# A two-layer decoder step on one core: the order of one engine's DMA issues in the expert stage

## The edit

GpSimd's loop is rewritten. The gather of block 1 is issued ahead of the loop, and inside it the gather of block `i+2` stands between the scatter of half 0 and the scatter of half 1 of block `i`; it waits for the transposes of block `i+1` (`tr_full`), now ahead of the copy of its indices. The wait for the landing of half 0's scatter and its `yb_open0` stand behind that gather. The last two blocks are written out behind the loop, each with both scatters first and then both landing waits. For this the number of blocks minus two is also kept (`quads_i[1]`, one more VectorE instruction per layer), and the scatter indices of the two halves have columns of their own. TensorE, ScalarE and SyncE have the same instructions in the same order.

```diff
             def gather(i):
+                counted(pool, Q["tr_full"], i)
                 pool.tensor_copy(gidx, tab[:, bass.ds(i, 1), 0]).then_inc(Q["gidx_set"], 1)
                 counted(pool, Q["gidx_set"], i)
-                counted(pool, Q["tr_full"], i)
                 pool.indirect_dma_start(out=xg, ...)
-            def scatter(i):
...
+            def scatter(i, hf):
+                pool.tensor_copy(sidx[:, 2 * hf:2 * hf + 2], tabq[:, 2 * hf:2 * hf + 2, bass.ds(i, 1), 1]).then_inc(Q["sidx_set"], 1)
+                counted(pool, Q["sidx_set"], i * 2 + (hf + 1))
+                counted(pool, Q[f"yd_done{hf}"], i + 2)
+                for a2 in range(2):
+                    pool.indirect_dma_start(out=y_quarters[l], ...).then_inc(Q[f"y_out{hf}"], 16)
+            def reopen(i, hf):
+                counted(pool, Q[f"y_out{hf}"], i * 32 + 32)
+                pool.sem_inc(Q[f"yb_open{hf}"], 1)
...
-            last = last_quad(pool, l)
-            with pool.Fori(0, last) as i:
-                gather(i + 1)
-                scatter(i)
-            scatter(last)
+            pool.wait_ge(S["plan_ready"], l + 1)
+            before_last = pool.value_load(quads_i[0:1, 1:2], ...)
+            gather(1)
+            with pool.Fori(0, before_last) as i:
+                scatter(i, 0)
+                gather(i + 2)
+                reopen(i, 0)
+                scatter(i, 1)
+                reopen(i, 1)
+            for i in (before_last, before_last + 1):
+                for hf in range(2):
+                    scatter(i, hf)
+                for hf in range(2):
+                    reopen(i, hf)
...
-            dve.tensor_scalar(quads_i[:, :], r1[:, 11, 1:2], -1.0, None, ALU.add).then_inc(S["plan_ready"], 1)
+            dve.tensor_scalar(quads_i[:, 1:2], r1[:, 11, 1:2], -2.0, None, ALU.add)
+            dve.tensor_scalar(quads_i[:, 0:1], r1[:, 11, 1:2], -1.0, None, ALU.add).then_inc(S["plan_ready"], 1)
```

More of the change, by code:

```diff
@@ L189, in build @@
         slot_i = sb("slot_i", [3, 2], I32)
-        quads_i = sb("quads_i", [1], I32)
+        quads_i = sb("quads_i", [2], I32)
         slot_pages = sb("slot_pages", [DEC_B * PAGES], I32)
@@ L221, in build @@
                   ("tab", MAX_QUADS * 4), ("tabq", 4 * MAX_QUADS * 4), ("pln", PLN_W), ("ptmp", MAX_CHUNKS * 8), ("ch", 3 * N_EXP),
-                  ("sidx", 2), ("gidx", 1), ("done", N_EXP), ("experts", MAX_QUADS), ("yy", 3 * 2 * D),
+                  ("sidx", 4), ("gidx", 1), ("done", N_EXP), ("experts", MAX_QUADS), ("yy", 3 * 2 * D),
                   ("lngb", 2048))
@@ L637, in gather @@
             def gather(i):
+                counted(pool, Q["tr_full"], i)
                 pool.tensor_copy(gidx, tab[:, bass.ds(i, 1), 0]).then_inc(Q["gidx_set"], 1)
                 counted(pool, Q["gidx_set"], i)
-                counted(pool, Q["tr_full"], i)
                 pool.indirect_dma_start(out=xg, out_offset=None, in_=x_rows[l],
                                         in_offset=bass.IndirectOffsetOnAxis(ap=gidx, axis=0)).then_inc(Q["xg_in"], 16)
-            def scatter(i):
-                pool.tensor_copy(sidx, tabq[:, 0:2, bass.ds(i, 1), 1]).then_inc(Q["sidx_set"], 1)
-                counted(pool, Q["sidx_set"], i * 2 + 1)
-                counted(pool, Q["yd_done0"], i + 2)
+            def scatter(i, hf):
+                pool.tensor_copy(sidx[:, 2 * hf:2 * hf + 2], tabq[:, 2 * hf:2 * hf + 2, bass.ds(i, 1), 1]).then_inc(Q["sidx_set"], 1)
+                counted(pool, Q["sidx_set"], i * 2 + (hf + 1))
+                counted(pool, Q[f"yd_done{hf}"], i + 2)
@@ L650, in scatter @@
                 for a2 in range(2):
                     pool.indirect_dma_start(
[L652 to L664, removed]
+                        out=y_quarters[l], out_offset=bass.IndirectOffsetOnAxis(ap=sidx[:, 2 * hf + a2:2 * hf + a2 + 1], axis=0),
@@ L666, in experts_pool @@
+                        in_=yb[:, hf, a2, :], in_offset=None, bounds_check=8 * TOK - 1, oob_is_err=False).then_inc(Q[f"y_out{hf}"], 16)
+            def reopen(i, hf):
+                counted(pool, Q[f"y_out{hf}"], i * 32 + 32)
+                pool.sem_inc(Q[f"yb_open{hf}"], 1)
             pool.sem_inc(Q["yb_open0"], 1)
             pool.sem_inc(Q["yb_open1"], 1)
-            last = last_quad(pool, l)
-            with pool.Fori(0, last) as i:
-                gather(i + 1)
-                scatter(i)
@@ L672, in experts_pool @@
-            scatter(last)
+            pool.wait_ge(S["plan_ready"], l + 1)
+            before_last = pool.value_load(quads_i[0:1, 1:2], min_val=2 * TOK // P - 2, max_val=MAX_QUADS - 2)
+            gather(1)
[10 more added lines that the diff above has]
+                    reopen(i, hf)
```

## What the kernel has to compute

```
g_idx = argmax over 4 groups of (sum of the top-2 scores in the group)
e_idx = the top-2 experts inside that group          # 2 of 16 experts per token
for e in range(16):
    hid = silu(xt @ wg[e]) * (xt @ wu[e])            # 1024 -> 512
    y   = y + gates[:, e] * (hid @ wd[e])            # 512 -> 1024
x <- LN(alpha * x + y)
```

## The kernel as it stood

| what | us |
|---|---|
| median of 3 runs | 1482.84 (1480.04 to 1492.35) |
| the profiled execution's own time | 1478.08 |
| span of the profiled execution | 1476.2 |
| expert stage of layer 0, first transposes to first read-back | 319.2 to 634.8 |
| expert stage of layer 1, the same | 1144.1 to 1447.5 |
| mean granted TensorE clock | 0.836 of full |

### Profiler output for the unedited kernel

One profiled execution on the slowest core, in us unless ns is written; L12 is line 12 of the kernel. 1 busy time (PEld: TensorE's weight loads), 2 busy tenths in 40 slices (PEclk: granted clock), 3 DMA queues, 4 the chain that ended last, 5 costly groups with the idle time before them and its releaser, 6 DMA issues.

```text
span 1476.2 us, 21318 instructions
## 1 busy us (share of the span) xinstructions
PE 1083.2 (73%) x8508; PEld 609.3 (41%) x8509; DVE 413.3 (28%) x847; ACT 152.2 (10%) x313; POOL 236.1 (16%) x356
## 2 busy tenths in 40 slices
PE   5994667735677676729999999998992654677670
PEld 4533443423344444415454554644442332444440
DVE  0598443520011010052332433324134000001005
ACT  1103232100000000011101111011000000000000
POOL 1393100030111111100202111020002010111110
PEclk9996667758788888859999999998995788788885
DMA  9502350628998859671563626544033697985863
GB/s 344 208 0 87 114 240 32 252 83 344 418 422 335 345 220 363 247 244 57 184 211 133 205 95 213 185 149 178 26 141 147 243 407 299 419 346 224 356 252 109
DMA packets 81195, 327.70 MB, mean 222 GB/s; under 512 B 7107, under 2 KB 16415, under 8 KB 72805
## 3 DMA queue, kind: packets, MB, share of 16 engines
q1 hardware_dynamic: 59469, 259.70, 45.1%
q0 software_dynamic: 16048, 50.69, 10.2%
q10 hardware_dynamic: 5616, 16.42, 3.2%
HBM read 297.20 MB, written 32.59 MB: 223 GB/s over the span
## 4 chain that ended last, share of the span: by engine, by line
PE 55%; DMA 22%; DVE 13%; issue 5%; POOL 3%; ACT 2%; SPq 1%; POOLq 0%; ACTq 0%; DVEq 0%
PE ps L1647 11%; PE ps L1569 11%; DMA scratch<-x_rows,scratch 8%; DMA ring<-in_w_e_up_dram 7%; DVE scratch L1304 5%; PE ps L1594 4%; DMA y_quarters<-scratch 4%; PE ps L1966 4%; PE ps L1866 4%; PE ps L1893 3%; PE ps L1685 2%; PE ps L1879 2%; PE ps L1831 2%; PE ps L1551 2%; DMA ring<-in_w_in_a_dram 1%
## 5 line engine op out<-in xcount | busy, mean ns | idle before, releaser
L1569 PE MATMUL ps<-ring,scratch 128*32 128x256 f32 x3840 | 262.6, 438 | 105.7 <-DMA ring<-in_w_e_up_dram 76.8
L1569 PEld LDWEIGHTS ps<-ring,scratch 128*32 128x32 f32 x3840 | 154.8, 126 | 204.3 <-issue 158.2
L1647 PE MATMUL ps<-xT,ring 128*128 128x320 f32 x640 | 186.6, 453 | 3.7 <-DMA ring<-in_w_in_a_dram 2.9
L1647 PEld LDWEIGHTS ps<-xT,ring 128*128 128x128 f32 x640 | 126.5, 200 | 65.0 <-issue 20.1
L1594 PE MATMUL ps<-ring,scratch 128*32 128x256 f32 x1920 | 115.2, 388 | 18.5 <-issue 9.2
L1213 DVE TENSOR_TENSOR scratch<-scratch,ps 64x512 f32<-64x512 f32 x30 | 20.6, 685 | 379.8 <-ACT scratch L834 379.8
L1551 PE MATMUL ps<-gen_sb,scratch 128*128 128x128 f32 x120 | 26.3, 389 | 109.0 <-DMA scratch<-x_rows,scratch 109.0
L1594 PEld LDWEIGHTS ps<-ring,scratch 128*32 128x32 f32 x1920 | 66.4, 112 | 61.5 <-issue 17.6
L1462 DVE SCALAR_TENSOR_TENSOR scratch<-scratch,ps 128x512 f32<-128x512 f32 x64 | 43.9, 687 | 137.7 <-PE ps L1893 130.6
L1304 DVE SCALAR_TENSOR_TENSOR scratch<-scratch 128x256 f32<-128x256 f32 x120 | 75.6, 707 | 0.0
L1551 PEld LDWEIGHTS ps<-gen_sb,scratch 128*128 128x128 f32 x120 | 21.1, 213 | 115.2 <-DMA scratch<-x_rows,scratch 114.0
(11 more groups left out here) (299 smaller groups left out, 1059.8 us busy)
## 6 DMA issues: line engine op xcount, KB each, us to landing
ring<-in_w_e_gate_dram SPq DMA_DIRECT2D x32, 2048.0 KB, 12.3
ring<-in_w_e_up_dram SPq DMA_DIRECT2D x32, 2048.0 KB, 16.5
ring<-in_w_e_down_dram SPq DMA_DIRECT2D x32, 2048.0 KB, 15.5
scratch<-in_state_ret_dram POOLq DMA_DIRECT2D x32, 512.0 KB, 5.9
ring<-in_w_in_c_dram SPq DMA_DIRECT2D x8, 2048.0 KB, 13.7
out_ret_sample_dram<-scratch POOLq DMA_DIRECT2D x32, 512.0 KB, 4.3
ring<-in_w_in_a_dram SPq DMA_DIRECT2D x5, 2048.0 KB, 21.6
ring<-in_w_in_c_dram SPq DMA_DIRECT2D x8, 1024.0 KB, 12.4
```

What stands on the lines that cost most here:

```text
L1569: ins = pe.matmul(ps[r0:r0 + CHUNK, B_GU + hf, a2 * 256:a2 * 256 + 256], xgT[:, k, c0:c0 + CHUNK], ring[:, slot + j, k * D_FF + n * 256:k ...
L1647: ins = pe.matmul(bank(j)[:, 0:TOK], w[:, k, k0:k0 + P], xT[:, k, :], start=k == 0, stop=k == KD - 1)
```

## A guess before measuring

TensorE, busiest at 73%, was taken to stand for gathers issued behind scatter landings. Gains of 61 us in the eight stretches and 5 outside took 1478.1 to 1412, plus 2 for the median: 1414 us, range 1394 to 1450.

## On the chip

The edit saved 3.4% of the run time.

The changed kernel took 1431.06 us (median of 4 runs, 1430.20 to 1434.55) against 1481.44 us (4 runs, 1475.49 to 1492.35): a ratio of 0.966, 95% interval 0.960 to 0.972, or 50 us. The forecast was 1414, its range 1394 to 1450. The profiled execution took 1431.27 us with a span of 1427.8, which is 48.4 less than before.

The account below looks back on a forecast made before the run.

Parts of the forecast that it names:

- The gather is hidden: Expert loop: issued 5.6 us behind half 0's down products, the gather lands within 17.6 us, under the 19.8 available.
- What goes with it, 68.1 + 21 us: Expert loop: 68.1 us of gather waits go, plus 21 us of half clock, 2.1 a block in ten blocks.
- What is late next: Expert stages: weights at 415 GB/s become the limit; TensorE's waits for them grow from 76.7 to about 100 us.
- The rule of the Trainium skill that spoke against the change: DMA engines take turns between queues with work, a packet at a time; equal turns would halve the weight loads.
- that rival: Expert weight loads at half rate during indirect DMAs: slower, 1498 us, deciding from 7.9 us lost a block; chance 0.05.
- The eight stretches, 61 us: Stretches between blocks' transposes in both expert stages: 61 us gained, as loads slide into the nearly empty one.
- the ends of 51.5 and 63.1: Bounds on the eight stretches' gain: 51.5 us if each keeps its bytes, 63.1 if the weight queue never pauses.
- Outside the stretches, 5 us: Two remaining gather waits, 1 us each, and each layer's last block's cold start, 1.5 each: 5 us, ends 0 and 16.
- The mixers are not touched, 0 us: Parts outside the expert stages: the change does not touch the mixers, so no time was counted there.
- The 2 us that I took for the median: Whole kernel: the runs' median lay 4.7 us above the profiled execution; 2 of these were added to the forecast.

Follow-up runs that it names:

- experiment 4: The changed kernel with half of the bytes of each expert weight load left out, products run as before: 1305.44 us.
- experiment 9: The kernel before and the changed kernel, each profiled once more with nothing changed: 1475.63 us and 1418.14 us.
- experiment 2: Against the changed kernel, the loop's gather moved behind both scatters, ahead of only the last landing wait: 1435.97 us, ratio to before 0.966.
- experiment 8: The kernel before with 8 filler matmuls of 128x512 ahead of each block's transposes in the loop: 1517.90 us, ratio 1.024.
- experiment 7: The changed kernel with 84 identity transposes ahead of each layer's first block, outside the loop: 1460.38 us.

## Looking back

### Why the prediction was right, and where its size was off

The direction, the mechanism and the range held; the gain was 50 us and not 66. By its steps:

- **The gather is hidden.** Right, with more room than I gave it: issued 5.2 us behind the down products (5.6 forecast) and landed after 12.1 at most, where I had allowed 17.6 for scatters and gather one behind the other.
- **What goes with it, 68.1 + 21 us.** Right: 68.1 us of waits and 21.6 us of PE busy time went. A block without waits is 24.6 to 25.4 us long (experiment 4), 25.4 forecast. That 21 came so close is in part luck. In the eight stretches TensorE was busy 26.18 us a block, and 23.00 in experiment 4's at the full clock, so the half clock cost 3.2 us a block and not the 2.1 read from one block. But the changed kernel still has 24.16: its granted clock is 0.85 to 0.97 in five of the eight, since it also falls when TensorE waits for weights (7.2 us at once in the stretch of 0.85).
- **What is late next.** Right in kind: gate/up waits for weights rose from 76.7 to 103.4 us, "about 100", and experiment 4 shows that the weights bind. The rule of the Trainium skill that spoke against the change (DMA: Bandwidth & Descriptors, Queues, rings and completion order) did not set the price here, if it is read as equal turns of equal packets. While the gather of the earlier trace rows was in flight (394.2 to 404.9), the weight queue moved 317 packets and the gather's 144, 3.93 MB against 0.52. In six of the eight stretches of the changed kernel all queues together moved 408 to 422 GB/s and the weight queue 383 to 392 of them, and a second gather cost 0.8 us, not the 5 of half rate. (The threshold of that rival was wrong as well: with its own terms, 28.7 less 2.4 plus the loss, a block reaches 36.55 at a loss of 10.3 us, not 7.9. The 0.8 is far below both.)
- **The eight stretches, 61 us.** Measured 56.9, between the ends of 51.5 and 63.1. This term was mis-sized by my choice: I let the loads slide into the nearly empty stretch (203 GB/s before) until the queue never pauses. They slid only in part: in the changed kernel it has 278 GB/s at 26.1 us, and layer 1's last has 314 at 28.1. In the first TensorE binds: it waits for no weights, and SyncE stands 23.8 us for gate/up products before it may ask for the next load. In the second the queue pauses too, and TensorE still waits 2.8 us for a load that SyncE could ask for only 7 us into the stretch.
- **Outside the stretches, 5 us.** Measured 0.4 (57.3 less 56.9). Ahead of the stretches 0.9 us were gained in layer 0 (85.8 to 84.9) and 3.3 in layer 1 (143.6 to 140.3). Behind them the last blocks grew by 2.5 (47.7 to 50.2) and 1.3 us (49.4 to 50.7): TensorE gets there sooner and waits there for the last experts' weights (5.0 us against none, and 11.3 against 7.6).
- **The mixers are not touched, 0 us.** Wrong for the profiled pair: 8.9 us longer (6.9 and 2.05). TensorE's instructions are the same; experiment 9 shows the 6.9 to be the granted clock of an execution. In the second profile of the changed kernel they are gone and its time was 1418.14. The cause of the 2.05 is not shown, but it does not belong to the change: layer 0's first transposes came at 319.2 to 321.1 us in the profiles of the loop of before and at 319.2 to 321.3 in those of the changed one.

So 66 forecast against 57 in the stages is the real miss, 4 of it in each of two terms; the rest of the way to the profiled pair's 48 lies in the parts that the change leaves alone, 6.9 us of it by the clock. The 2 us that I took for the median made no difference.

### What to carry to other kernels

When an in-order engine both stores results and fetches the next inputs, issue the fetch ahead of the wait for the store's landing; in this kernel that one step (experiment 2) brought nearly all of the gain, and half a block more of lead hardly any. Before summing the wait that goes, ask what the freed engine will run into: here a third of 89 us went to the weight queue. Judge such a change by the stretches that it touches, since stretches that it doesn't touch differed by 15 us between executions, and keep an eye on the instruction loads when a loop's code grows or moves.

### What the runs showed that I had not expected

- A little more code can make TensorE's expert loop load its instructions again: 8 matmuls more in it, or 84 transposes ahead of it, made layer 1's stage load 0.80 MB of instructions instead of 0.20, and that stage was 39 and 44 us longer (experiment 8: 303.4 to 342.1, its own filler in it; experiment 7: 275.8 to 319.4). Layer 0's stage kept to 0.21 MB in both; what decides is not shown.
- The stretch between the expert stages, unchanged in all kernels here, took 503.9 to 519.0 us by its share of half clock.
- With the weight queue nearly full, a second gather of 0.5 MB per block cost 0.8 us.
